# The first units of a two-layer backbone: TensorE's opening steps reordered, weight splits and one gated block moved inside their engines' turns

## The chip, the cores and the metric

One Trainium2 chip, all 8 cores. Each core runs the same program on its own slice of the latent grid (8 of 64 columns, with the neighbours that convolution and attention window need) and on all 256 context tokens. No data passes between cores. The metric is device time in microseconds of the slowest core.

## What is computed

Two layers over 512 latent tokens and 256 context tokens, width 1024. Layer 0 is a gated convolution and an MLP, layer 1 neighbourhood attention and an MLP. Shift, scale and gate come from a conditioning vector by a 1024 x 6144 matrix per layer ("ada"). The part that this change touches:

```python
def modulate(h, shift, scale):
    return h * (1.0 + scale) + shift

def short_conv_mixer(h, w_in, w_conv, w_out):
    b_gate, c_gate, v = jnp.split(h @ w_in, 3, axis=-1)
    return (b_gate * depthwise_conv_centred(c_gate * v, w_conv)) @ w_out

# in reference(), layer 0
sh1, sc1, gt1, sh2, sc2, gt2 = ada_terms(c, ada_w[i], ada_b[i])       # silu(c) @ w + b, split in 6
h = modulate(rmsnorm(x, norm1_g[i]), sh1, sc1)
x = x + gt1 * short_conv_mixer(h, conv_in_w[j], conv_w[j], conv_out_w[j])
x = x + gt2 * squared_relu_mlp(modulate(rmsnorm(x, norm2_g[i]), sh2, sc2), mlp_w1[i], mlp_w2[i])
```

## The kernel before

**Units.** Every weight matrix is cut into 512 KB units. Units 0 to 23 are the input matrix of the convolution, three for each block of 128 channels: role 0 gives c, role 1 gives v, role 2 gives b. Units 24 to 31 (`U_CONV_OUT` on) are its output matrix, units from 32 on (`U_MLP0`) the MLP, and so on to the end. An fp32 product is made of three fast ones: weights and activations are each split into a high part and a rest, and TensorE adds high x high, rest-weight x high and high-weight x rest. For a unit that is 8 blocks `k` x 3 = 24 matmuls (L734, in `narrow_units`).

**Splitting a unit.** ScalarE copies the high part (`split_hi`, tile `w_hi`, L892). VectorE subtracts to get the rest (`split_lo`, tile `w_lo`, L1098), and for units 4 to 23 GpSimd does the first 320 of 1024 columns (L556). There are 4 buffers (`SPLITS`), so `split_hi(u)` waits until TensorE has finished unit `u - 4`. `split_next(u)` is `u + 3`: in the turn of unit `u` ScalarE and VectorE split unit `u + 3`.

**The first four units** (`start`, `FIRST = 4`) run while the activations are still being made. For each `k`: `terms(k)` is 32 small matmuls (L622) that make shift and scale from two ada tiles, the "pair" `k` loaded by DMA (tile `ada_pe`); ScalarE copies them out (`ada_parts`, L929); `sums(k)` is 4 small matmuls (L631); VectorE then makes the scale and the normed block (L1163 to L1175), ScalarE `h_hi` (L934), VectorE `h_lo` (L1179). A list written by hand, `START_STEPS`, says in which order TensorE takes these with the products: `("hi", k, units)` is two matmuls a unit (w_hi with h_hi, w_hi with h_lo), `("lo", k, units)` one (w_lo with h_hi), all at L647. Every engine runs its instructions in program order, so a step whose input isn't there holds all that follow. After `hl_done` of block `k`, VectorE's `first_norm` splits units: 0 and 1 with `k = 0`, then one more with each `k`.

**Turns.** After the start each engine goes through `unit(u)` in order of `u`. On VectorE a turn of role 1 begins with `conv(u)` (tile `conv_u`, L1227 to L1235), and each turn then has `split_lo`, the turn's ada products, and for role 2 at the end `conv(u)` (two taps `conv_y` L1243, then the gated block `conv_g` L1250 and L1252). An ada product (L1112, tile `ada_products`) is a multiply and sum over a 128 x 1024 ada tile that VectorE does for all tiles after the first 16; `ada_per_unit(u)` says how many a turn has. 48 of them must be made before the norm that follows unit 31; each frees part of a 5-tile buffer that the sync engine refills by DMA (`ada_load`, L515), in one queue with the weight loads (`load`, L506). ScalarE makes `g_hi` from the gated block (`gate_hi`, L942), GpSimd `g_lo` (L573). Unit 24 reads the gated block 7, made in turn 23, with its last three matmuls.

Each engine's turns touch these lines: VectorE `unit` L1270, ScalarE `unit` L982, `first_norm` L923 and L1154, the event loops at L1032 and L1386.

Of the kernel before, what the change touches and what calls it, by code (L numbers as in the profile page):

```python
# [56 lines left out]
U_CONV_OUT = U_CONV_IN + 3 * KT  # L57
# [8 lines left out]
AHEAD = 3  # L66
SPLITS = 4
FIRST = 4
# [3 lines left out]

START_STEPS = [("hi", 0, (0,)), ("hi", 0, (1,)), ("terms", 1), ("lo", 0, (0,)), ("sums", 1), ("lo", 0, (1,)),
# [8 lines left out]
for unit in (2, 3):  # L82
# [76 lines left out]
def ada_per_unit(u):  # L159

    if u < U_CONV_OUT:
        return 1 if u % 3 == 2 else 2
    if u < U_MLP0:
        return 1 if u < U_CONV_OUT + 4 else 0
    if u < U_MLP0 + KT:
        return 2
    if u < U_V - 3:
        return 2 if u % 4 == 0 else 1
    return 0
# [115 lines left out]
def build(nc, wts, adas, xh, xk, params, consts, rpb, out):  # L285
# [93 lines left out]
    with ExitStack() as es:  # L379
# [213 lines left out]
        def _(pe):  # L593
            def claim(use):

                before = PLAN[use][3]
                if before is not None:
                    pe.wait_ge(*freed(before))
                return bank(use)

            def start():
# [24 lines left out]
                def sums(k):  # L626

                    dst = bank(("ada", k))
                    pe.wait_ge(parts_set, k + 1)
                    for part in range(2):  # L630
                        mm = pe.matmul(dst[:, 2 * P + 2 * part:2 * P + 2 * part + 2], PARTS[:, k % 2, part * P:(part + 1) * P],  # L631
                                       PICK[:, :], start=True, stop=True, skip_group_check=True)
                    mm.then_inc(sums_mm, 1)
# [6 lines left out]
                inverse_rows(0)  # L640
                sums(0)
                dsts = [claim(("unit", u)) for u in range(FIRST)]

# [235 lines left out]
        def _(act):  # L879
# [102 lines left out]
            def unit(u):  # L982
                split_hi(split_next(u))

# [47 lines left out]
            for ev in EVENTS:  # L1032
                what = ev[0]
                if what == "start":
# [8 lines left out]
                    first_norm()  # L1043
                    split_hi(FIRST)
                    for u in range(FIRST):
# [47 lines left out]
        def _(dve):  # L1093
# [60 lines left out]
            def first_norm():  # L1154
# [4 lines left out]
                for k in range(KT):  # L1159
# [21 lines left out]
                    ins.then_inc(hl_done, 1)  # L1181
                    for u in range(0 if k == 0 else k + 1, min(k + 2, FIRST)):
                        split_lo(u)
                    for op in {KT - 3: (0,), KT - 2: (1,), KT - 1: (2, 3)}.get(k, ()):
# [85 lines left out]
            def unit(u):  # L1270
                if u < U_CONV_OUT and u % 3 == 1:

                    conv(u)
                if u + AHEAD > FIRST:
                    split_lo(split_next(u))
                for op in ada_order(u):
                    ada_product(op)
                if u < U_CONV_OUT:
                    if u % 3 == 2:
                        conv(u)  # L1280
# [105 lines left out]
            for ev in EVENTS:  # L1386
                what = ev[0]
                if what == "start":
# [7 lines left out]
                    dve.wait_ge(pads_set, 1)  # L1396
                    split_lo(FIRST)
                    for u in range(FIRST):
# [191 lines left out]
```

## Time and profile before

| | |
|---|---|
| median of 3 runs | 740.27 us (740.01 to 741.57) |
| the profiled execution's own time | 740.22 us |
| its span on the slowest core (core 1) | 738.3 us |
| spans of the 8 cores | 735.2 to 738.3 us |
| TensorE (PE) matmuls busy | 710.2 us, 96% |
| VectorE (DVE) busy | 448.8 us, 61% |
| ScalarE (ACT) busy | 252.7 us, 34% |
| GpSimd (POOL) busy | 102.7 us, 14% |
| chain that ended last, by engine | PE 73%, DVE 15%, issue 5%, DMA 5% |

Busy times are shares of the whole span; the engine that bounds one stretch can be idle in another. All stretches below are in us from the start of the span of the named core. In a timeline a matmul's length is longer than the distance to the next one, since matmuls overlap in the array: the cost of one is the distance of starts. "L647 w_hi" rows are the start's products, "L734" rows the later units.

### The profile page before, as it was taken

The page shows a single profiled execution, that of the slowest core. Times are in us where ns is not written, and L with a number is a line of the kernel's source. Part 1 is how long each engine was busy: PE and PEld are TensorE (multiplying, and loading weights), DVE is VectorE, ACT ScalarE, POOL GpSimd, SP SyncE. Part 2 cuts the span into 40 slices and gives each one's busy share as a digit, 9 for nine tenths or more (in the row PEclk, how much of TensorE's full clock was granted, in tenths as well). Part 3 has the DMA queues.
Part 4 walks back from the last instruction along what each step waited for, and adds up shares of the span by engine and source line. Part 5 has one row for each costly group of instructions (what it writes and reads, how often), then busy time and mean ns, then how long its engine had stood idle before and what let it go on. Part 6 is the DMA issues. An engine that isn't in the chain of part 4 may idle for free.

```text
span 738.3 us, 9657 instructions; the slowest of 8 cores (735.2 to 738.3 us)
## 1 busy us (share of the span) xinstructions
PE 710.2 (96%) x3658; PEld 584.2 (79%) x3658; DVE 448.8 (61%) x756; ACT 252.7 (34%) x398; POOL 102.7 (14%) x81
## 2 busy tenths in 40 slices
PE   9698999997999999999999999999999999999995
PEld 5477899996978999999999999999877698744332
DVE  4459999998759997567765776666581233330002
ACT  5233333323336532453235322543251333221111
POOL 0002434322002310121012100210020320000000
PEclk9699999998999999999999999999999999999998
DMA  8997558758513777465657898853229871399992
GB/s 249 320 329 249 192 185 255 253 187 263 168 58 87 231 225 229 143 202 168 204 193 216 249 275 239 226 196 115 86 60 315 285 251 58 102 327 341 308 343 103
DMA packets 42957, 156.60 MB, mean 212 GB/s; under 512 B 4768, under 2 KB 5152, under 8 KB 42784
## 3 DMA queue, kind: packets, MB, share of 16 engines
q1 hardware_dynamic: 42768, 155.24, 66.8%
q0 software_dynamic: 144, 0.75, 0.4%
q8 instruction: 29, 0.48, 0.3%
q14 instruction: 16, 0.13, 0.1%
HBM read 155.71 MB, written 0.26 MB: 211 GB/s over the span
## 4 chain that ended last, share of the span: by engine, by line
PE 73%; DVE 15%; issue 5%; DMA 5%; ACT 1%; SPq 1%; POOL 0%; DVEq 0%; ACTq 0%; POOLq 0%
PE ps L734 51%; PE ps L760 8%; DVE ada_products L1112 7%; PE ps L751 6%; DMA raw_w<-wts 2%; DMA ada_pe<-adas 2%; PE ps L647 2%; DVE w_lo L1098 2%; PE ps L766 2%; DVE conv_y L1243 1%; PE ps L622 1%; DVE normed L1203 1%; PE ps L834 1%; PE ps L818 1%; DVE h_lo L1212 1%
## 5 line engine op out<-in xcount | busy, mean ns | idle before, releaser
L734 PE MATMUL ps<-h_hi,w_hi 128*128 128x440 f32 (+1 forms) x480 | 174.4, 366 | 2.9 <-DVE w_lo L1098 2.5
L1098 DVE TENSOR_TENSOR w_lo<-raw_own,w_hi 128x1024 fp32r<-128x1024 f32 (+2 forms) x105 | 135.3, 1291 | 65.4 <-ACT w_hi L892 64.4
L734 PE MATMUL ps<-h_lo,w_hi 128*128 128x440 f32 (+1 forms) x480 | 174.1, 365 | 0.9 <-DVE h_lo L1212 0.3
L1112 DVE CUSTOM_DVE_ANT_0 ada_products<-ada_tiles,silu_rows 128x1024 f32<-128x1024 f32 x128 | 172.5, 1348 | 2.9 <-DVE ada_sums L1112 2.2
L734 PE MATMUL ps<-h_hi,w_lo 128*128 128x440 f32 (+1 forms) x480 | 173.6, 364 | 0.0
L892 ACT ACTIVATE w_hi<-raw_own 128x1024 fp32r<-128x1024 f32 x105 | 109.4, 1051 | 133.4 <-PE ps L734 127.9
L734 PE MATMUL ps<-g_hi,w_hi 128*128 128x440 f32 x320 | 117.1, 366 | 3.8 <-ACT g_hi L942 3.8
L734 PE MATMUL ps<-g_hi,w_lo 128*128 128x440 f32 x320 | 116.9, 365 | 0.0
L734 PE MATMUL ps<-g_lo,w_hi 128*128 128x440 f32 x320 | 116.5, 364 | 0.4 <-POOL g_lo L573 0.4
L734 PEld LDWEIGHTS ps<-h_hi,w_hi 128*128 128x128 f32 x480 | 90.2, 188 | 12.3 <-issue 5.5
L734 PEld LDWEIGHTS ps<-h_lo,w_hi 128*128 128x128 f32 x480 | 89.6, 188 | 9.6 <-DVE h_lo L1212 3.1
L734 PEld LDWEIGHTS ps<-h_hi,w_lo 128*128 128x128 f32 x480 | 90.1, 188 | 6.8 <-issue 0.2
L578 POOL TENSOR_TENSOR g_lo<-relu,g_hi 128x440 fp32r<-128x440 f32 x32 | 41.3, 1291 | 264.4 <-ACT relu L970 264.4
L734 PEld LDWEIGHTS ps<-g_hi,w_hi 128*128 128x128 f32 x320 | 60.7, 190 | 8.2 <-ACT g_hi L942 4.1
L734 PEld LDWEIGHTS ps<-g_lo,w_hi 128*128 128x128 f32 x320 | 60.6, 189 | 5.3 <-POOL g_lo L573 1.0
L734 PEld LDWEIGHTS ps<-g_hi,w_lo 128*128 128x128 f32 x320 | 60.6, 189 | 3.8
L1261 DVE SCALAR_TENSOR_TENSOR x_kept<-ps,ada,x_kept 128x184 f32<-128x184 f32 x80 | 32.0, 441 | 37.8 <-PE ps L734 36.8
L556 POOL TENSOR_TENSOR w_lo<-raw_own,w_hi 128x320 fp32r<-128x320 f32 (+1 forms) x21 | 31.5, 1501 | 90.2 <-ACT w_hi L892 90.1
L967 ACT ACTIVATE relu<-ps 128x440 f32<-128x440 f32 x32 | 17.2, 537 | 70.1 <-PE ps L734 70.1
L1439 DVE COPY sums<-ps 128x512 f32<-128x512 f32 x1 | 0.7, 691 | 66.4 <-PE ps L760 66.4
L766 PEld LDWEIGHTS ps<-consts,sums 128*128 128x128 f32 x96 | 11.5, 191 | 10.3 <-issue 6.5
L915 ACT ACTIVATE h_hi<-normed,ada 128x184 fp32r<-128x184 f32 (+1 forms) x32 | 14.1, 478 | 13.7 <-DVE normed L1203 13.7
(179 smaller groups left out, 664.2 us busy)
## 6 DMA issues: line engine op xcount, KB each, us to landing
raw_own<-wts SPq DMA_DIRECT2D x120, 512.0 KB, 5.4
ada_tiles<-adas SPq DMA_DIRECT2D x80, 512.0 KB, 4.8
ada_pe<-adas SPq DMA_DIRECT2D x16, 512.0 KB, 18.3
raw_w<-wts SPq DMA_DIRECT2D x16, 512.0 KB, 18.2
raw_h<-wts SPq DMA_DIRECT2D x14, 512.0 KB, 15.9
raw_ada<-wts SPq DMA_DIRECT2D x12, 512.0 KB, 9.5
raw_g<-wts SPq DMA_DIRECT2D x9, 512.0 KB, 14.6
raw_x<-wts SPq DMA_DIRECT2D x9, 512.0 KB, 16.9
```

The lines of the kernel that those rows point to most:

```text
L556: pool.tensor_tensor(*lo_parts(u, 0, split_columns(u))).then_inc(lo_pool, 1)
L578: pool.tensor_tensor(GL[:, s, :], AA[:, s % 2, :], GH[:, s, :].bitcast(F32), ALU.subtract).then_inc(g_lo, 1)
L647: mm = pe.matmul(dsts[u][:, 0:TOKH], narrow(split, u)[:, k, :], act_[:, k, :], start=(k == 0 and split is WH and act_ is HH), stop=last)
L734: mm = pe.matmul(dst[:, 0:tok], narrow(split, u)[:, k, :], act_[:, k, 0:tok], start=(k == 0 and pass_ == 0), stop=(k == KT - 1 and pass_ = ...
L751: mm = pe.matmul(bank(("v", half, t))[0:TW, :], h[:, k, t * TW:(t + 1) * TW], wide(split, u)[:, kk, :], start=(k == 0 and pass_ == 0), sto ...
L760: mm = pe.matmul(dst[kk * NQ:(kk + 1) * NQ, :], queries[:, k0 + kk, :], raw[:, kk, :], start=first, stop=last)
L766: mm = pe.matmul(dst[:, j * NQ:(j + 1) * NQ], src(j), STACK, start=True, stop=True, skip_group_check=True)
L892: act.activation(WH[:, u % SPLITS, :], RAWS[PLACE_OF[u][0]][:, :], ACT.Copy).then_inc(hi_done, 1)
L967: act.activation(RR[:, s % 2, :], bank(("unit", u))[:, 0:TOK], ACT.Relu).then_inc(act_free, 1)
L1098: dve.tensor_tensor(*lo_parts(u, split_columns(u), D)).then_inc(lo_done, 1)
L1112: dve.tensor_tensor_reduce(JUNK[:, :], AR[:, n % ADA_SLOTS, :], CB[:, cond, :], 1.0, 0.0, ALU.mult, ALU.add, ACC[:, cond, tile:tile + 1]). ...
L1261: ins = dve.scalar_tensor_tensor(X[:, k, a:b], y[:, a:b], ADA[:, 0, cond, gate + k:gate + k + 1], X[:, k, a:b], ALU.mult, ALU.add)
```

## The change

- `START_STEPS` is rewritten. `terms(1)` moves ahead of the first products: it is now called in `start` straight after `sums(0)`. Later `terms(k)` comes before the products of block `k - 1`, and each `sums(k)` stands behind two units' "hi" steps instead of behind "lo" steps. The number of products, terms and sums is the same. The order of the loads is the same.
- Units 4 to 7: both engines now split unit `u + 4` in the turn of unit `u` for `u < 4`, at the head of ScalarE's turn and ahead of the products in VectorE's. The calls ahead of the loop are gone, and turn 4 splits nothing.
- `first_norm` on VectorE splits unit `k` with block `k` (before: units 0 and 1 with block 0, unit `k + 1` with block `k`).
- VectorE's gated block of unit 23 is made at the head of turn 23, ahead of `split_lo(26)`; the turn has no ada product any more.
- Ada products: turns 0 to 3 have 1 each (before 2, 2, 1, 2), turns 21 to 23 have 1, 1, 0 (before 2, 2, 1), turns 24 to 31 have 2, 2, 1, 1, 1, 1, 1, 1 (before 1, 1, 1, 1, 0, 0, 0, 0). The sum up to the norm after unit 31 is 44 in both, besides the 4 in the start.

```diff
-START_STEPS = [("hi", 0, (0,)), ("hi", 0, (1,)), ("terms", 1), ("lo", 0, (0,)), ("sums", 1), ("lo", 0, (1,)),
-               ("hi", 1, (0, 1)), ("terms", 2), ("lo", 1, (0, 1)), ("sums", 2), ("hi", 0, (2,)), ("hi", 1, (2,)),
-               ("lo", 0, (2,)), ("lo", 1, (2,)), ("hi", 2, (0, 1, 2)), ("terms", 3), ("lo", 2, (0, 1, 2)), ("sums", 3),
-               ("hi", 0, (3,)), ("hi", 1, (3,)), ("hi", 2, (3,)), ("terms", 4), ("lo", 0, (3,)), ("lo", 1, (3,)), ("sums", 4),
-               ("hi", 3), ("terms", 5), ("lo", 2, (3,)), ("lo", 3, (0, 1)), ("sums", 5),
...
+START_STEPS = [("hi", 0, (0,)), ("hi", 0, (1,)), ("sums", 1), ("lo", 0, (0,)), ("terms", 2), ("hi", 1, (0, 1)), ("sums", 2),
+               ("lo", 1, (0,)), ("lo", 0, (1,)), ("lo", 1, (1,)), ("hi", 0, (2,)), ("hi", 1, (2,)), ("terms", 3),
+               ("hi", 2, (0, 1)), ("sums", 3), ("hi", 2, (2,)), ("lo", 2, (0, 1)), ("hi", 0, (3,)), ("hi", 1, (3,)),
+               ("hi", 2, (3,)), ("lo", 0, (2,)), ("terms", 4), ("hi", 3, (0, 1)), ("sums", 4), ("hi", 3, (2, 3)),
+               ("lo", 1, (2,)), ("lo", 2, (2,)), ("lo", 0, (3,)), ("terms", 5), ("hi", 4, (0, 1)), ("sums", 5), ("hi", 4, (2, 3)),
...
 def ada_per_unit(u):
+    if u < FIRST or U_CONV_OUT - 3 <= u < U_CONV_OUT:
+        return 1 if u < U_CONV_OUT - 1 else 0
     if u < U_CONV_OUT:
         return 1 if u % 3 == 2 else 2
     if u < U_MLP0:
-        return 1 if u < U_CONV_OUT + 4 else 0
+        return 2 if u < U_CONV_OUT + 2 else 1
...
                 sums(0)
+                terms(1)
                 dsts = [claim(("unit", u)) for u in range(FIRST)]
...
             def unit(u):
-                split_hi(split_next(u))
+                split_hi(u + FIRST if u < FIRST else split_next(u))
...
-                    split_hi(FIRST)
                     for u in range(FIRST):
                         unit(u)
...
-                    for u in range(0 if k == 0 else k + 1, min(k + 2, FIRST)):
-                        split_lo(u)
+                    if k < FIRST:
+                        split_lo(k)
...
             def unit(u):
-                if u < U_CONV_OUT and u % 3 == 1:
+                if u < U_CONV_OUT and (u % 3 == 1 or u == U_CONV_OUT - 1):
 
                     conv(u)
-                if u + AHEAD > FIRST:
+                if u < FIRST:
+                    split_lo(u + FIRST)
+                elif u > FIRST:
                     split_lo(split_next(u))
                 for op in ada_order(u):
                     ada_product(op)
                 if u < U_CONV_OUT:
-                    if u % 3 == 2:
+                    if u % 3 == 2 and u < U_CONV_OUT - 1:
                         conv(u)
...
-                    split_lo(FIRST)
                     for u in range(FIRST):
                         unit(u)
```

## Rows read from the trace of the kernel before

**Rows 1.** TensorE's waits on core 1 over the whole span: total, times, longest.

```profile
PE ps L734 <- ACT g_hi L942: 3.8, 1, 3.8
...
PE ps L622 <- DMA ada_pe<-adas: 3.1, 2, 2.5
PE ps L734 <- DVE w_lo L1098: 2.5, 2, 2.1
```

**Rows 2.** TensorE's timeline on core 1, 15 to 85 us: start, length, idle before.

```profile
24.46 1.93 PE L622 MATMUL ps<-ada_pe,silu_c 128*32 128x128 f32 x32 [2.50 <-DMA ada_pe<-adas]
...
29.91 1.10 PE L647 MATMUL ps<-h_hi,w_hi 128*128 128x456 f32 x2 [1.42 <-ACT h_hi L934]
...
47.16 1.08 PE L622 MATMUL ps<-ada_pe,silu_c 128*32 128x128 f32 x32
...
64.15 0.45 PE L734 MATMUL ps<-h_hi,w_hi 128*128 128x456 f32 x1 [0.40 <-DVE w_lo L1098]
...
71.48 0.44 PE L734 MATMUL ps<-h_hi,w_hi 128*128 128x456 f32 x1 [2.14 <-DVE w_lo L1098]
```

**Rows 3.** The sync engine's issue of pair 2's second tile, core 1.

```profile
9.12 0.73 SPq L521 DMA_DIRECT2D ada_pe<-adas  x1
```

**Rows 4.** The DMA view of that same issue: size, us to landing.

```profile
ada_pe<-adas SPq DMA_DIRECT2D x1, 512.0 KB, 19.4
```

**Rows 5.** Stretches of core 1: busy by engine, granted clock, DMA share, GB/s.

```profile
38.00:40.00 2.00, 2.00 (x15) 1.49 (x17) 1.42 (x2) 0.28 (x1) 0.00 (x0) 0.67 1.01 379
95.00:105.00 10.00, 10.00 (x50) 9.08 (x50) 9.84 (x15) 4.33 (x6) 3.38 (x3) 1.00 0.71 212
172.00:173.00 1.00, 0.00 (x0) 0.00 (x0) 0.93 (x3) 0.00 (x0) 0.00 (x0) 0.71 0.89 365
179.00:180.00 1.00, 1.00 (x6) 0.93 (x5) 1.00 (x2) 0.00 (x0) 0.00 (x0) 0.87 0.38 71
```

**Rows 6.** TensorE's timeline on core 0, 28 to 30 us.

```profile
29.04 1.10 PE L647 MATMUL ps<-h_hi,w_hi 128*128 128x456 f32 x2 [1.42 <-ACT h_hi L934]
```

**Rows 7.** A stretch of core 0 at the clock's return.

```profile
32.00:33.00 1.00, 1.00 (x19) 0.52 (x11) 0.00 (x0) 0.38 (x1) 0.00 (x0) 0.99 1.01 287
```

**Rows 8.** VectorE's timeline on core 1, 60 to 85 us.

```profile
69.92 1.42 DVE L1098 TENSOR_TENSOR w_lo<-raw_own,w_hi 128x704 fp32r<-128x704 f32 x1
71.26 1.89 DVE L1112 CUSTOM_DVE_ANT_0 ada_products<-ada_tiles,silu_rows 128x1024 f32<-128x1024 f32 x1
...
79.87 0.35 DVE L1227 TENSOR_TENSOR conv_u<-ps,conv_c 128x200 f32<-128x200 f32 x1
...
80.71 0.88 DVE L1098 TENSOR_TENSOR w_lo<-raw_own,w_hi 128x704 fp32r<-128x704 f32 x1
```

**Rows 9.** TensorE's timeline on core 1, 158 to 196 us.

```profile
174.28 0.73 PE L734 MATMUL ps<-g_hi,w_hi 128*128 128x440 f32 x1 [3.78 <-ACT g_hi L942]
...
175.78 0.73 PE L734 MATMUL ps<-g_lo,w_hi 128*128 128x440 f32 x1 [0.41 <-POOL g_lo L573]
```

**Rows 10.** VectorE's timeline on core 1, 148 to 196 us.

```profile
163.41 1.23 DVE L1112 CUSTOM_DVE_ANT_0 ada_products<-ada_tiles,silu_rows 128x1024 f32<-128x1024 f32 x1 [0.15 <-DVE ada_sums L1112]
...
169.08 1.23 DVE L1098 TENSOR_TENSOR w_lo<-raw_own,w_hi 128x1024 fp32r<-128x1024 f32 x1
...
173.21 0.41 DVE L1252 TENSOR_TENSOR conv_g<-ps,conv_y 128x256 f32<-128x256 f32 x1
```

**Rows 11.** ScalarE's timeline on core 1, 60 to 196 us.

```profile
89.86 1.04 ACT L892 ACTIVATE w_hi<-raw_own 128x1024 fp32r<-128x1024 f32 x1
...
166.12 1.99 ACT L892 ACTIVATE w_hi<-raw_own 128x1024 fp32r<-128x1024 f32 x2
173.65 0.57 ACT L942 ACTIVATE g_hi<-conv_g 128x440 fp32r<-128x440 f32 x1 [5.54 <-DVE conv_g L1252]
```

**Rows 12.** GpSimd's timeline on core 1, 55 to 196 us.

```profile
174.30 1.43 POOL L573 TENSOR_TENSOR g_lo<-conv_g,g_hi 128x440 fp32r<-128x440 f32 x1 [12.14 <-ACT g_hi L942]
```

**Rows 13.** The sync engine's timeline on core 1, weight load of unit 10.

```profile
66.94 0.36 SPq L506 DMA_DIRECT2D raw_own<-wts  x1
```

7 rows, old and new, of the table START_STEPS are left out of this document.

## The prediction

> **What bounds the kernel now.** Three views, in this order. First TensorE's waits over the whole span [rows 1]. TensorE is busy for 96% of it, so only a wait or a slow clock of TensorE itself can be worth anything, and the reader sees a list of few and short ones. Two of them lie in stretches that the change rewrites, one at the gated block (3.8 us, once) and two for the rests of weight units (2.5 us). Second, TensorE's timeline says where they are: 2.14 us ahead of unit 5 and 0.40 ahead of unit 4 [rows 2], 3.78 and 0.41 us inside unit 24 [rows 9]. Third, the granted clock by stretch: it is 0.5 from early in the start until shortly after 39 us (0.67 over 38 to 40), and it falls again during the wait of unit 24 (0.71 over 172 to 173) and is back at about 179.3 (0.87 over 179 to 180) [rows 5]. So the long wait costs twice, once while it lasts and once afterwards. At the full clock TensorE does 50 matmuls in 10 us [rows 5], 0.20 us each, and 0.40 at half.
>
> Everything else in the rewritten stretches is work: a unit is 24 matmuls, 4.9 us, and between unit 5 and unit 24 TensorE waits for nothing.
>
> **Part 1: the start, up to unit 4.** Same 96 product matmuls, same terms and sums. On core 1 `terms(1)` began at 24.46 because pair 1 landed then [rows 2]; the changed order begins it at the same moment, since the loads are unchanged. Four product matmuls that before ran while TensorE waited for that pair (units 0 and 1, block 0) now come behind it, at half clock: 4 x 0.40 = 1.6 us lost. Against that, the 1.42 us idle at 29.91, the wait for `h_hi` of block 1 [rows 2], is covered: between `sums(1)` and the first product of block 1 there now stands `terms(2)`, 1.9 us at half clock, and its pair is there in time. By issue and landing it arrives at 9.12 + 19.4 = 28.5 [rows 3, 4], and TensorE reaches it at 24.46 + 1.93 (terms) + 1.6 (four products) + 0.8 (sums, twice the 0.4 of full clock) + 0.4 (one "lo") = 29.2. With an equal clock the two nearly cancel: -0.2 us. The wait of 0.40 ahead of unit 4 stays, since VectorE still makes two ada products between the last `h_lo` and this unit's rest.
>
> What is left is the clock. On core 1 it came back at 39.3, 9.4 us after the first burst that no longer had a hole in it (29.91). Now TensorE works without a hole from 24.46. On core 0 the burst that began at 29.04 [rows 6] was at the full clock by 32.0 [rows 7], 3.0 us later. If the same happened from the second stretch of work in the new order, at 29.2, the clock would be back at 32.2: 7.1 us earlier, worth 7.1/2 = 3.5 us. The other end is 0, if it returns at 39.3 as before; the nearest core to the slowest is nearer to that. I take the middle, 1.8 us, and keep both ends. Sum of part 1: 1.8 - 0.2 = 1.6 us gained, bounds -0.5 to 3.5.
>
> The Trainium skill (TensorE: Matmul & The Clock Gate, section "Part 1: The HAM clock gate") says that the array is throttled by default and that sustained matmul work releases it shortly after it begins, at a point that varies from run to run. By that rule alone part 1 would stand at its upper end, about 3.3 us. The same section speaks against the change too, for idle time throttles, and the new order is idle from the end of `sums(0)` until pair 1 has come. The trace of core 1 agrees with the second half and only partly with the first: the clock was at half when `terms(1)` ran (1.93 us against 1.08 at full clock, rows 2), and it stayed there for 14.8 us of nearly steady work.
>
> **Part 2: units 5 to 7.** Before, VectorE made the rest of unit 5 in turn 2, behind four ada products and the convolution of unit 1: it started at 69.92 and ended at 71.3 [rows 8], and unit 5 began at 71.48. Now it is in turn 1, behind one product and the convolution. Two products of 1.2 to 1.9 us [rows 8, 10] plus the one moved behind go from in front of it, 3.7 us at least, so it ends at 67.6 on the old clock of core 1, and TensorE leaves unit 4 at 64.15 + 4.9 = 69.1. ScalarE's copy for it needs only TensorE's end of unit 1, which is before unit 4 starts. The wait of 2.14 us goes whole. What is late next? Units 6 and 7: each has one product of at most 1.9 us and one split of 1.4 in front of it, and the two taps and the gated block of turn 2, about 2.2 us. From 67.6 that is 1.9 + 1.4 = 70.9 for unit 6 (needed at 74.0) and 1.9 + 2.2 + 1.4 = 76.4 for unit 7 (needed at 78.9). Before, unit 7's rest ended at 80.71 + 0.88 = 81.59 [rows 8] and its unit began at 81.74, so here the margin grows from 0.15 us to over 2. GpSimd's share of unit 7 stands behind its `g_lo` of block 0, which is some 1.5 us more, still inside. Gain of part 2: 2.1 us, bounds 1.0 (another 1.1 lost to a late unit 7) to 2.2.
>
> **Part 3: the gated block of unit 23.** In VectorE's timeline the reader sees it finished at 173.21 + 0.41 = 173.6 [rows 10], `g_hi` starts at 173.65 [rows 11] and TensorE goes on at 174.28 [rows 9]. Ahead of it stood the second ada product of turn 21 (163.41, 1.23 us and its gap, 1.4), the second one of turn 22 (1.4), the rest of unit 26 (169.08, 1.13 until the next instruction starts) and turn 23's product (1.3) [rows 10]. All four go from in front: 5.2 us, and the block is done at 168.4. ScalarE comes to it when it has copied unit 27, which waits for TensorE's end of unit 23. Unit 24's first 21 matmuls end at 174.28 - 3.78 = 170.5, so unit 23 ended at 170.5 - 21 x 0.20 = 166.3, and the copy is done at 167.3 (before, two copies in a row ended at 168.1 [rows 11]). `g_hi` is thus done at 168.9, and `g_lo` 1.43 us later [rows 12], at 170.4. TensorE asks for the first at 170.5 and for the second at 170.9. Both waits go: 3.78 + 0.41 = 4.2 us. With no hole the clock has no reason to fall: from 174.28 to 179.3 TensorE worked 5.0 us at half clock less the 0.41 of waiting, and gets half of 4.6 back, 2.3 us. Sum 6.5 us.
>
> All this holds if VectorE is no later against TensorE than before. TensorE comes 1.6 + 2.1 = 3.7 us earlier. VectorE has three ada products fewer ahead of turn 4 (7 before, 4 now), 3 x 1.2 to 1.9 us = 3.6 to 5.7 (those beside GpSimd's splits are the long ones), and starts its turns 1.6 us earlier itself: 5.2 to 7.3 us. It was 10.5 us behind TensorE in turn 4 (`conv_u` at 79.87, unit 4 done at 69.3) [rows 8], and now is less. Lower bound of part 3: if a wait of 2 us stays and the clock still falls, 6.5 - 2 - 2.3 = 2.2. Upper: 7.0, for a core where the clock stayed low longer.
>
> **The moved products.** Ten are made in turns 24 to 31 where there were four. Six times 1.2 us on VectorE in 8 turns of 4.9 us each, in which it idles at the residual until TensorE has ended the unit; they come before that wait and hide in it. Cost 0; uncovered it would be at most the one product of turn 31, 1.2 us.
>
> **The sum.** 1.6 + 2.1 + 6.5 = 10.2 us. From unit 32 on nothing differs: TensorE leads, every buffer is handed on by its progress, and the rest is shifted. Span 738.3 - 10.2 = 728.1; around it lie 740.22 - 738.3 = 1.9 us, so **730.0 us**. The profiled execution and the median of the runs, 740.27, are 0.05 apart, so nothing is added.
>
> **The rivals.**
>
> *The start gains nothing, the rest does* (22%). The clock comes back as late as before, perhaps because a hole opens between `sums(1)` and pair 2 on a core that is early. For: 0.2 us is lost at equal clock. Against: the hole at 29.91 is gone. 740.2 - (-0.2 + 2.1 + 6.5) = 731.8.
>
> *The wait of unit 24 moves to its next releaser* (13%). If VectorE's lag isn't shortened, or ScalarE's copy of unit 27 lands behind a late end of unit 23, `g_lo` arrives 2 us late and the clock drops again: part 3 gives 2.2. For: the margin of `g_lo` is only 0.5 us. 740.2 - (1.6 + 2.1 + 2.2) = 734.3.
>
> *The start gains its upper end* (12%). 3.3 + 2.1 + 6.5 = 11.9: 728.3.
>
> *The weight loads come late* (4%), the case of the other sign. The sync engine's queue holds both kinds of loads in order, and `ada_load` waits for products that now come later: the load of unit 10 stood at 66.94 [rows 13], right behind an ada load that waits for product 5, which moves from turn 0 to turn 1, and product 7 from turn 1 to turn 3. Each of the units 10 to 23 would then wait for its weights. It decides against the change where 14 units lose over 10.2/14 = 0.73 us each. Against: ScalarE needs unit 10 at 89.86 [rows 11], 23 us after the issue, while the order moves it by some 5 us. At 1.0 us a unit: 740.2 - 10.2 + 14 = 744.
>
> The forecast itself has 49%. What a measurement of this kernel can tell from no change is about 0.2%, 1.5 us. Faster by more needs only one of parts 2 and 3 to work: 0.94; within: 0.02; slower: 0.04. The range takes in the first three cases and both ends of the clock: 727.0 to 734.5.
>
> **What would show it.** In TensorE's waits of the changed kernel the line from `conv_g`/`g_hi` (3.8) is gone or under 0.5, and `w_lo` has 0.4 left in place of 2.5. The clock is 1.0 in every stretch from the start's end until the norm after unit 31. Unit 5 begins 4.9 us after unit 4. `terms(1)` and `terms(2)` carry the only waits for DMA, and unit 4 begins at about 62.5 in place of 64.15. The number would be wrong if the half clock lasted to 39 on the slowest core, if ScalarE waits for weights in turns 7 to 20, or if a wait for `g_lo` over 1 us shows in unit 24.

## The result and the profile after

The changed kernel took 730.15 us (median of three runs, 729.46 to 731.10), the kernel before 740.34 us beside it: a ratio of 0.986, with an interval of 0.984 to 0.988. The forecast was 730.0 us with a range of 727.0 to 734.5. The profiled execution took 730.15 us, 10.07 less than that of before (740.22). Disturbed runs, in which the cores of a die ran longer at a lower clock, are left out of every time and ratio here (a fourth run of the changed kernel took 804.25 us, and with it the median would be 730.62).

First the cores of the changed kernel: span and mean granted clock of each.

```profile
core 1: 725.2 us, clock 0.986
core 2: 728.3 us, clock 0.988
...
core 5: 722.6 us, clock 0.989
...
core 7: 728.2 us, clock 0.985
```

The forecast followed core 1, the slowest before at 738.3 us. It is not the slowest any more: it gained 13.1 us, while core 2 went from 736.3 to 728.3. So the right number needs a second reading, by core. Read as a mean over the eight cores, from the starts of the same instructions in both traces:

```
us from the span's start         before                 after                 gained
unit 4 begins                     62.80 (61.6 to 64.1)    61.64 (60.3 to 63.1)    1.16
unit 4 to the norm after unit 31 147.45 (146.9 to 148.1) 137.72 on every core    9.73
from that norm to the end        526.61                  526.16                  0.45
span                             736.86                  725.51                 11.35
```

Most of the gain lies in the middle row, which holds parts 2 and 3, and there every core of the changed kernel is alike. The start gave little, and unevenly: core 1 went from 64.15 [rows 2] to 61.16, core 2 only from 63.18 to 63.12.

TensorE's waits in the changed kernel, over the whole span of core 2 (total, times, longest), which answer to [rows 1]:

```profile
PE ps L623 <- DMA ada_pe<-adas: 5.4, 1, 5.4
PE ps L720 <- DVE squares_queries L1349: 3.5, 2, 3.1
PE ps L649 <- ACT h_hi L936: 3.1, 2, 2.6
PE ps L762 <- DMA raw_w<-wts: 1.6, 5, 0.7
```

The two lines that parts 2 and 3 were to remove are gone: no `g_hi`, no `w_lo` of 2.1. The third line is the surprise, a wait of 2.6 us for an `h_hi` in the start. TensorE's timeline of the same core shows where it is (start, length, idle before); the rows answer to [rows 2]:

```profile
24.23 1.93 PE L623 MATMUL ps<-ada_pe,silu_c 128*32 128x128 f32 x32 [5.41 <-DMA ada_pe<-adas]
...
28.57 1.08 PE L623 MATMUL ps<-ada_pe,silu_c 128*32 128x128 f32 x32
30.20 0.65 PE L649 MATMUL ps<-h_hi,w_hi 128*128 128x456 f32 x2 [0.55 <-ACT h_hi L936]
...
53.74 0.65 PE L649 MATMUL ps<-h_hi,w_hi 128*128 128x456 f32 x2 [2.60 <-ACT h_hi L936]
...
63.12 0.44 PE L736 MATMUL ps<-h_hi,w_hi 128*128 128x456 f32 x1
```

`terms(1)` waits for its pair, as before, and is at half clock (1.93 us). `terms(2)` takes 1.08 us: full clock from 28 on, with no hole ahead of it. At the full clock it is too short to cover the wait for `h_hi` of block 1 whole, and 0.55 us of the 1.42 are left at 30.20. Then comes a hole at 53.74, at block 6. TensorE's wait is for ScalarE, which waits for VectorE. VectorE's timeline of core 2 gives the cause, and what became of [rows 8] and [rows 10]:

```profile
50.53 1.23 DVE L1113 CUSTOM_DVE_ANT_0 ada_products<-ada_tiles,silu_rows 128x1024 f32<-128x1024 f32 x1 [3.04 <-DMA ada_tiles<-adas]
...
52.24 0.81 DVE L1176 SCALAR_TENSOR_TENSOR normed<-x_with_neighbours,scale_terms,ps 128x200 f32<-128x200 f32 x2
...
65.55 0.88 DVE L1099 TENSOR_TENSOR w_lo<-raw_own,w_hi 128x704 fp32r<-128x704 f32 x1
...
162.91 0.42 DVE L1253 TENSOR_TENSOR conv_g<-ps,conv_y 128x256 f32<-128x256 f32 x1
```

VectorE stood 3.04 us at ada product 0, whose tile had not landed, and behind it in VectorE's order is the norm of block 6. The sync engine's queue on that core shows the issue, and the DMA view its size and the time to landing:

```profile
31.75 3.03 SPq L516 DMA_DIRECT2D ada_tiles<-adas  x2
```

```profile
ada_tiles<-adas SPq DMA_DIRECT2D x2, 512.0 KB, 18.7
```

31.75 + 18.7 = 50.45 us, and the product begins at 50.53: when its tile has landed. The same wait is there on all cores, 0 to 7: 2.12, 0.17, 3.04, 1.90, 0.66, 1.67, 3.11 and 2.81 us. It is shortest on core 1, the one that I followed.

On core 2 the hole cost twice. Stretches of core 2 (busy and count of TensorE, its weight loads, VectorE, ScalarE, GpSimd; granted clock; DMA share; GB/s):

```profile
27.00:28.00 1.00, 1.00 (x7) 0.92 (x5) 0.00 (x0) 0.00 (x0) 0.00 (x0) 0.71 0.94 311
53.00:54.00 1.00, 0.26 (x1) 0.29 (x2) 0.42 (x3) 0.87 (x3) 0.00 (x0) 1.00 1.02 344
55.00:56.00 1.00, 1.00 (x6) 0.95 (x6) 0.60 (x2) 0.00 (x0) 0.00 (x0) 0.50 1.03 340
57.00:58.00 1.00, 1.00 (x4) 0.85 (x4) 0.42 (x3) 0.90 (x2) 0.00 (x0) 0.50 1.10 344
58.00:59.00 1.00, 1.00 (x6) 0.89 (x5) 1.00 (x3) 0.00 (x0) 0.00 (x0) 0.85 0.91 315
```

The clock came back at 27.6 (0.71 over 27 to 28), where before it was half until 34.6 on this core and 39.3 on core 1 [rows 5]. Then it fell again after the hole, from about 55 to 58.3. What the start won there it lost here. So it went on cores 2, 6 and 7, with holes of 2.4 to 2.7 us at block 6; on cores 0, 3 and 5, with holes of 1.2 to 1.7 us, the clock held.

The end of unit 23 in the changed kernel, core 2: ScalarE's and GpSimd's timelines, for [rows 11] and [rows 12], and TensorE's with the first matmul of unit 24 and the two that read `g_hi` and `g_lo` of the last block.

```profile
163.61 0.56 ACT L944 ACTIVATE g_hi<-conv_g 128x440 fp32r<-128x440 f32 x1
```

```profile
164.24 1.20 POOL L574 TENSOR_TENSOR g_lo<-conv_g,g_hi 128x440 fp32r<-128x440 f32 x1 [7.51 <-ACT g_hi L944]
```

```profile
162.38 0.36 PE L736 MATMUL ps<-g_hi,w_hi 128*128 128x440 f32 x1
...
166.59 0.36 PE L736 MATMUL ps<-g_hi,w_hi 128*128 128x440 f32 x1
...
166.99 0.36 PE L736 MATMUL ps<-g_lo,w_hi 128*128 128x440 f32 x1
```

`g_hi` is done at 164.2 and `g_lo` at 165.4; TensorE asks for them at 166.6 and 167.0. The margins are 2.4 and 1.55 us, and they are so on every core. (Units 4 to 23 take 4.96 us each, those from 24 on 4.81.)

### The profile page after: what moved, and what is told of

Read it like the earlier page. It is cut to its first block, busy times and chain, and to the rows that moved or that the text cites. A ratio compares the mean times of both kernels' runs of the same rounds, so it can differ in the third digit from the quotient of the medians.

```text
span 728.2 us, 9661 instructions; the slowest of 8 cores (722.6 to 728.3 us)
## 1 busy us (share of the span) xinstructions
PE 706.0 (97%) x3658; PEld 583.2 (80%) x3658; DVE 448.0 (62%) x756; ACT 252.8 (35%) x398; POOL 101.7 (14%) x81
## 4 chain that ended last, share of the span: by engine, by line
PE 86%; DMA 5%; SPq 4%; DVE 3%; ACT 1%; issue 1%; DVEq 0%; ACTq 0%
PE ps L736 65%; PE ps L762 8%; PE ps L753 6%; SPq L522 3%; DMA raw_w<-wts 3%; DMA ada_tiles<-adas 3%; PE ps L768 2%; PE ps L649 1%; DVE normed L1204 1%; PE ps L836 1%; PE ps L820 1%; DVE h_lo L1213 1%; PE ps L680 1%; SPq L507 1%; PE ps L826 0%
## 6 DMA issues: line engine op xcount, KB each, us to landing
raw_w<-wts SPq DMA_DIRECT2D x16, 512.0 KB, 18.7
```

## The experiments

They ran on two chips, which I call the second and the third, with the kernel before beside them. On the second chip the kernel before itself took 748.6 to 757.0 us, and the last stage, behind the norm of the queries, ran some 13 us longer in every kernel on several cores (91.6 us in place of 78.4). The granted clock shows why: on those cores it was 0.81 in this stage (on cores 4 and 5 of the first kernel below from 528 us on), as here on core 4 of the kernel with the old gated block.

```profile
660.00:730.00 70.00, 70.00 (x288) 26.08 (x284) 0.00 (x0) 10.38 (x23) 0.00 (x0) 0.81 0.78 260
```

On core 0 of the same execution it was 1.00 over 660 to 718. For this chip I judge by stretches that end before that stage. "Unit 4" is the mean start of unit 4 over the cores, "middle" the mean from it to the norm after unit 31.

**The old start with the rest of the change** (second chip).

```diff
-START_STEPS = [("hi", 0, (0,)), ("hi", 0, (1,)), ("sums", 1), ...   # the order of the change
+START_STEPS = [("hi", 0, (0,)), ("hi", 0, (1,)), ("terms", 1), ...  # the order of before
-                terms(1)                                            # after sums(0)
-                    if k < FIRST:
-                        split_lo(k)
+                    for u in range(0 if k == 0 else k + 1, min(k + 2, FIRST)):
+                        split_lo(u)
```

> The changed kernel with its start put back: the old list of TensorE's steps, terms(1) back in its old place, VectorE's splits of units 0 to 3 as before. Theory (the start gained what the forecast said, 1.6 us, less a new wait of about 2 us that stands in the changed trace): unit 4 begins some 1.2 us later than in the changed kernel, 62.8 us as a mean over the cores against 61.6, and the time is 731.8. TensorE's wait for h_hi of block 6 (1.2 to 2.7 us in the changed kernel) is gone, the hole ahead of block 1 (1.42) is back. Rival (the start gave nothing that reaches the end, all of the gain is parts 2 and 3): 730.6, within 0.5.

Measured: 738.4 to 747.6 us, ratio 0.986 (0.982 to 0.991). Unit 4 at 61.5, middle 137.7 as in the changed kernel. The two kernels below, which have the new start, reach unit 4 on the same chip at 60.4 and 60.9. So the new start is worth 0.7 to 1.1 us here, a little less than the 1.2 expected, and the middle owes it nothing.

**The old place of the rests of units 5 to 7, with the old products of turns 0 to 3** (second chip).

```diff
-                split_hi(u + FIRST if u < FIRST else split_next(u))
+                split_hi(split_next(u))
-                if u < FIRST:
-                    split_lo(u + FIRST)
-                elif u > FIRST:
+                if u + AHEAD > FIRST:
                     split_lo(split_next(u))
...
+    if u < FIRST:
+        return (2, 2, 1, 2)[u]
```

(unit 4's splits back ahead of the loop, and the counts of turns 24 to 31 back to 1 x7, 0)

> The changed kernel with the splits of units 5 to 7 put back at their old places, and 2, 2, 1, 2 ada products in turns 0 to 3 (7 in place of 10 then follow in turns 24 to 31). Theory (part 2 is worth one wait of 2.1 us): a wait of 2.1 us for w_lo ahead of unit 5 is back and the time is 732.7. Rival (VectorE's lag carries on, and so the gated block of unit 23 is late again too): over 1 us of waiting in unit 24 as well, the clock falls there, and the time is 735 or more.

Measured: 742.4 and 742.8 us, ratio 0.991 (0.988 to 0.994); middle 141.6 (140.7 to 142.5), 3.9 more than 137.7. That is neither the 2.1 of the theory nor the rival, since no wait came back in unit 24. TensorE's waits on its core 6, then the timeline rows and a stretch of the same core:

```profile
PE ps L738 <- DVE w_lo L1102: 2.5, 2, 2.1
```

```profile
67.80 0.45 PE L738 MATMUL ps<-h_hi,w_hi 128*128 128x456 f32 x1 [2.12 <-DVE w_lo L1102]
```

```profile
70.00:71.00 1.00, 1.00 (x4) 0.85 (x4) 0.93 (x3) 0.00 (x0) 0.00 (x0) 0.50 1.00 373
```

and of its core 2, where the same wait stood:

```profile
67.44 0.44 PE L738 MATMUL ps<-h_hi,w_hi 128*128 128x456 f32 x1 [2.15 <-DVE w_lo L1102]
```

```profile
68.00:69.00 1.00, 1.00 (x7) 0.90 (x6) 1.00 (x1) 0.00 (x0) 0.03 (x1) 1.00 0.87 360
```

Waits of 2.12 and 2.15 us: after the one the clock is 0.50 for some 3.4 us, after the other it stays 1.00. It fell on 6 of 8 cores, not on cores 0 and 2. These two give the price of the wait alone: a middle of 140.7, 3.0 us more than in the changed kernel. On cores 4, 5 and 6, with a wait of the same length and a fall, the middle is 141.7, so the fall costs another 1.0 us. Unit 5 itself takes 6.6 us in place of 4.96 there, 1.6 more, but TensorE then comes later to units 6 to 8 and 24 and doesn't stand the small waits that it has on cores 0 and 2, the longest 0.27 us ahead of unit 7.

That was in the trace of before too, on cores that I did not read. Its core 5, at unit 5, by timeline and by stretch:

```profile
68.95 0.45 PE L734 MATMUL ps<-h_hi,w_hi 128*128 128x456 f32 x1 [2.14 <-DVE w_lo L1098]
```

```profile
70.00:71.00 1.00, 1.00 (x4) 0.86 (x4) 1.00 (x3) 0.00 (x0) 0.00 (x0) 0.50 1.42 389
```

Cores 0, 3, 5 and 7 show this fall, cores 1, 2, 4 and 6 do not.

**The old gated block of unit 23** (second chip).

```diff
-                if u < U_CONV_OUT and (u % 3 == 1 or u == U_CONV_OUT - 1):
+                if u < U_CONV_OUT and u % 3 == 1:
-                    if u % 3 == 2 and u < U_CONV_OUT - 1:
+                    if u % 3 == 2:
...
+    if U_CONV_OUT - 3 <= u < U_CONV_OUT:
+        return (2, 2, 1)[u - U_CONV_OUT + 3]
...
+        return (1, 1, 1, 1, 1, 1, 1, 0)[u - U_CONV_OUT]
```

> The changed kernel with part 3 put back: the gated block of unit 23 at the end of its turn, 2, 2, 1 ada products in turns 21 to 23. Theory (the wait and the slow clock behind it are worth 6.5 us): a wait for g_hi of 2.5 to 3.8 us in unit 24, a granted clock of 0.5 for 3 to 7 us behind it, 737.1 us. Rival (VectorE is less far behind now, so the wait is under 2 us and the clock holds): 732.5.

Measured: 743.9 to 745.9 us, ratio 0.991 (0.981 to 1.001); middle 142.96 (142.7 to 143.9), 5.2 more. TensorE's timeline on its core 3:

```profile
165.87 0.47 PE L738 MATMUL ps<-g_hi,w_hi 128*128 128x440 f32 x1 [2.04 <-ACT g_hi L946]
...
167.37 0.47 PE L738 MATMUL ps<-g_lo,w_hi 128*128 128x440 f32 x1 [0.84 <-POOL g_lo L576]
```

and a stretch of it:

```profile
168.00:169.00 1.00, 1.00 (x5) 0.92 (x4) 0.86 (x4) 0.99 (x1) 0.85 (x2) 0.56 0.00 0
169.00:170.00 1.00, 1.00 (x4) 0.89 (x4) 1.00 (x2) 0.57 (x1) 0.00 (x0) 0.50 0.81 119
```

The wait for `g_hi` is 2.04 us where it was 3.78 [rows 9], that for `g_lo` 0.84 where it was 0.41, and the clock falls after them on all eight cores: a shorter wait than the theory had, and a fall that the rival did not have. The two put-backs (this kernel and the one before it) together are 3.9 + 5.2 = 9.1 of the 9.7 us of the middle, so the two parts are nearly additive and hold nearly the whole of it.

**Place and counts of part 3, each alone** (third chip): the first undoes only the place of the gated block (the first four lines of the diff above), the second only the counts (its last three).

> The changed kernel with only the place of unit 23's gated block put back to the end of its turn; the ada products of turns 21 to 23 stay at 1, 1, 0. In the run with all of part 3 put back, unit 4 to the norm took 143.0 us against 137.7. Theory (by the forecast's sum the split of unit 26 and the product of turn 23 were 2.4 of the 5.2 us in front of the block; the product is gone either way, so 1.1 us is left in front): no wait over 0.5 us in unit 24 and the clock holds, 137.7 to 138.2, same time as the changed kernel. Rival (the place is what decides): a wait of 1 us or more and in some cores the half clock, 140 or more.

> The changed kernel with only the ada products of turns 21 to 23 put back to 2, 2, 1 (7 in turns 24 to 31); the gated block of unit 23 stays at the head of its turn. Theory (two products of 1.4 us each stay in front, the product and the split of turn 23 don't; VectorE was 1.3 us early in the forecast's sum): the block comes 1 to 2 us late for g_lo, unit 4 to the norm takes 138.5 to 139.5, the clock falls on no core or on few. Rival (VectorE has caught up with TensorE by turn 22, so the second products hide): 137.7.

Measured: with the old place the middle is 137.7, the same as with the new one (727.41 us). With the old counts it is 138.9 on all cores, 1.2 more (728.13 us). TensorE's timeline on core 3 of the second:

```profile
165.36 0.47 PE L738 MATMUL ps<-g_lo,w_hi 128*128 128x440 f32 x1 [0.83 <-POOL g_lo L576]
```

One wait of 0.83 us is left and the clock holds. Both runs came out as their theories said. So the two halves of part 3 cover for each other: the new place alone takes away 4.1 of the 5.2 us, the new counts alone all of them. VectorE's rows say why. Counted from the start of unit 24, the gated block was ready at 5.75 us with all of part 3 undone, at 3.5 with the new place alone, at 1.95 with the new counts alone and at 0.94 in the changed kernel. At 1.95 `g_lo` still came 0.5 us before TensorE asked, at 3.5 it came 0.8 us after. The forecast took "5.2 us from in front"; the 3.8 of the counts were enough, and the place of the block then adds margin, not time.

**The changed kernel again, unedited** (third chip).

> The changed kernel itself, unedited, as the reference for the three beside it on the same chip. Unit 4 begins at 60.5 to 61.6 us as a mean over the cores, every core has a wait of 0 to 3 us for h_hi of block 6 behind VectorE's product 0, and no wait over 0.5 us lies between unit 4 and the norm after unit 31. About 730 us.

Measured: 727.31 us against 739.03 for before, ratio 0.985 (0.983 to 0.986); unit 4 at 60.8, waits for `h_hi` of block 6 of 0.60 to 2.16 us on 7 of 8 cores. The stretches came as expected, the time 2.7 us under the 730 expected: both kernels are a little faster on this chip than on the first. It is the base of what follows.

**Product 0 one block later** (second chip). If VectorE's stand at ada product 0 is what holds up the start, then a product 0 behind block 6 removes it. The products of the start go from 4 to 3, and turn 0 makes two.

```diff
-ADA_START = 4
+ADA_START = 3
...
+    if u == 0:
+        return 2
...
-                    for op in {KT - 3: (0,), KT - 2: (1,), KT - 1: (2, 3)}.get(k, ()):
+                    for op in {KT - 2: (0,), KT - 1: (1, 2)}.get(k, ()):
```

> The changed kernel with the first ada products one block later in the start (product 0 with block 6, products 1 and 2 with block 7, product 3 in turn 0 behind the split of unit 4). Theory (in the changed start VectorE stands up to 3 us at product 0 until its tile has come by DMA, and TensorE's wait for h_hi of block 6 follows from it): that wait is gone on every core, unit 4 begins at 60.3 as a mean over the cores in place of 61.6, and the time is 729.0. Rival (the loads of the pairs or VectorE's own work per block bound the start anyway): unit 4 at 61.3 or later, 730.5.

Measured: 736.5 and 745.7 us, ratio 0.989 (0.963 to 1.016), which alone says nothing. The stretches do: unit 4 at 59.1 (57.8 to 62.0) where the two kernels with the unedited start had 60.4 and 60.9, and no core waits for `h_hi` at block 6. Its VectorE timeline, core 2:

```profile
49.08 0.82 DVE L1182 SCALAR_TENSOR_TENSOR h_lo<-normed,ada,h_hi 128x200 fp32r<-128x200 f32 x2 [0.58 <-ACT h_hi L938]
49.82 1.22 DVE L1115 CUSTOM_DVE_ANT_0 ada_products<-ada_tiles,silu_rows 128x1024 f32<-128x1024 f32 x1
```

The product is behind the `h_lo` of block 6 and finds its tile there. TensorE still stands 0.53 us ahead of unit 4 for its `w_lo`, against 0.40.

**The same with the old start** (third chip): the edit above and the first experiment's together. It asks what the order of steps is worth when nothing on VectorE covers it.

> The product of the ada tile one block later in the start, as in the run before with that edit (unit 4 at 59.1 as a mean over the cores), but with the old list of TensorE's steps and terms(1) at its old place. Theory (the reorder of the steps is worth something once the tile no longer holds it: two holes of 1.4 and 0.75 us gone and the clock back earlier): unit 4 begins at 61.5 here, 2.4 us later than with the new steps, and the time is 2.4 us above that of the new steps with the same edit. Rival (moving the product is all, the order of the steps is worth nothing): unit 4 at 59.1 to 59.6.

Measured: 728.53 us, ratio 0.987 (0.985 to 0.989), unit 4 at 61.8. TensorE's timeline of its core 4 has the holes of the old order again:

```profile
28.78 1.10 PE L651 MATMUL ps<-h_hi,w_hi 128*128 128x456 f32 x2 [1.41 <-ACT h_hi L938]
...
36.22 0.85 PE L651 MATMUL ps<-h_hi,w_hi 128*128 128x456 f32 x3 [0.75 <-ACT h_hi L938]
```

Unit 4 at 61.8 against 58.8 in the next kernel and 59.1 in the one before: with product 0 out of the way the new order is worth 2.7 to 3.0 us, as its theory said (2.4). Neither comparison is clean, since the 59.1 is from the second chip and the 58.8 has the tiles' order changed too. With product 0 in its place the new order is worth about 1. (The old start doesn't care where product 0 is: unit 4 at 61.5 with it early, on the second chip, and at 61.8 with it late, on the third.)

**Product 0 later and its tiles earlier** (third chip): the edit of product 0, and the two `ada_load(n)` issued ahead of the tables and of unit 4's load.

```diff
+            for n in range(2):
+                ada_load(n)
...
-            for n in range(ADA_START // 2):
-                ada_load(n)
```

> The changed kernel with the ada product one block later, and the first two ada tiles loaded ahead of the tables and of unit 4. Theory (with the product one block later the tile is there in time on every core, so its load order no longer matters): unit 4 at 59.1 as a mean, as with the product alone. Rival (on the cores that come earliest it is still the tile): unit 4 at 58.5, and the earliest cores gain.

Measured: 726.27 us, ratio 0.984 (0.982 to 0.985), unit 4 at 58.8: 2.1 earlier than in the unedited kernel, of which the time shows 1.0. It lies between the theory (59.1) and the rival (58.5), so the earlier load adds little to the later product; TensorE's waits are now for the pairs (0.4 to 1.27 us) behind the first one.

**Matmuls that keep the clock** (third chip). In the changed kernel `terms(1)` runs at half clock behind a stand of TensorE of 3.6 to 5.4 us. Here five matmuls of ones, whose results nobody reads, stand between `sums(0)` and `terms(1)`, on top of the edit of product 0.

```diff
+                for _ in range(5):
+                    pe.matmul(dsts[3][:, :], ONES[:, :], free(ONES[:, 0:1], [[0, 4], [1, P]]), start=True, stop=True,
+                              skip_group_check=True)
                 terms(1)
```

> The changed kernel with the ada product one block later, and five matmuls of ones (512 columns, 0.86 us each at full clock) put into the bank of unit 3 between sums(0) and terms(1), where TensorE is idle for 4 to 6 us. Their result is overwritten. Theory (the half clock at the head of the start comes from this idle stretch and costs half its length): the granted clock is 1.0 on every core from 18 us on, terms(1) takes 1.08 us in place of 1.93, unit 4 begins at 57.5 as a mean and within 1 us of it on every core (without the matmuls 57.8 to 62.0), and the slowest core gains 2 us or more. Rival (then the pairs' arrival is what holds TensorE, so holes open ahead of terms(2) to terms(4), the clock falls all the same): unit 4 at 59 with holes of 1 to 2 us ahead of these.

Measured: 726.05 us, ratio 0.983 (0.981 to 0.985), unit 4 at 58.6. TensorE's timeline of core 2 (its first row is the five matmuls, of which each shows as two records), and one stretch of it:

```profile
17.61 4.54 PE L647 MATMUL ps<-ones 128*128 128x512 f32 x10
22.07 1.08 PE L625 MATMUL ps<-ada_pe,silu_c 128*32 128x128 f32 x32
...
26.99 1.08 PE L625 MATMUL ps<-ada_pe,silu_c 128*32 128x128 f32 x32 [2.16 <-DMA ada_pe<-adas]
...
32.30 1.08 PE L625 MATMUL ps<-ada_pe,silu_c 128*32 128x128 f32 x32 [1.32 <-DMA ada_pe<-adas]
```

```profile
18.00:40.00 22.00, 18.52 (x192) 13.66 (x191) 12.88 (x29) 7.99 (x16) 0.00 (x0) 1.00 1.01 338
```

All terms take 1.08 us and the clock is 1.00 from 18 to 40 us; it is so on 6 of 8 cores, and on cores 0 and 4 it fell between about 28 and 35. So the idle time ahead of `terms(1)` is why the start ran at half clock. But the time hardly moves, and unit 4 is at 58.6, nearer to the rival's 59 than to the 57.5 of the theory: 726.05 us is hardly apart from the 726.27 above, and the runs of the two kernels overlap. TensorE gets through sooner and waits 2.16 and 1.32 us for pairs 2 and 3, which come by DMA engines that are busy all the time (1.01, 338 GB/s).

**The same with the earlier tiles, and then with pair 2 ahead of unit 2** (third chip). If the pairs' arrival is what holds the start now, their order in the queue should matter.

```diff
-START_LOADS = [("pair", 0), ("unit", 0), ("unit", 1), ("pair", 1), ("unit", 2), ("pair", 2), ("unit", 3)]
+START_LOADS = [("pair", 0), ("unit", 0), ("unit", 1), ("pair", 1), ("pair", 2), ("unit", 2), ("unit", 3)]
```

> The changed kernel with the ada product one block later, the first two ada tiles loaded ahead of the tables and unit 4, and the five matmuls of ones ahead of terms(1). Theory (after the tile the pairs' arrival sets the start on the cores whose clock is full; the matmuls help the slowest cores alone): unit 4 at 58.6 as a mean, no core over 60.6, 726.0. Rival (matmuls and tile order add up): unit 4 at 57.8 or earlier as a mean.

> The kernel beside it with pair 2 loaded ahead of unit 2. Theory (with a full clock TensorE waits 1.3 to 2.2 us for pair 2): that wait shrinks by 1.5 us, the time the 512 KB take, unit 4 begins 0.5 to 1.5 us earlier, and the time is 725.2. Rival (pair 3, pair 4 and VectorE's work per block then hold the same end): only the wait moves, unit 4 within 0.3 us of the kernel beside it.

Measured: 726.22 us (ratio 0.978, 0.969 to 0.987) and 724.63 us (ratio 0.976, 0.967 to 0.984), with unit 4 at 58.7 (58.6 expected, though core 0 at 61.05 is over the 60.6 that no core was to pass) and 57.5. The kernel before ranged from 737.8 to 747.4 us beside them, so these ratios are not to be set against those above; the two times are, since they ran beside each other and their runs do not overlap. TensorE's timeline of core 3 of the second:

```profile
26.99 0.65 PE L654 MATMUL ps<-h_hi,w_hi 128*128 128x456 f32 x2 [0.68 <-ACT h_hi L941]
...
31.46 1.08 PE L625 MATMUL ps<-ada_pe,silu_c 128*32 128x128 f32 x32 [1.06 <-DMA ada_pe<-adas]
...
57.38 0.44 PE L741 MATMUL ps<-h_hi,w_hi 128*128 128x456 f32 x1 [0.52 <-DVE w_lo L1104]
```

The wait for pair 2 is gone on this core (0.25 to 0.63 us on the three that keep one) and 1.06 is left for pair 3. Unit 4 came 1.2 us earlier, within what the theory gave, but mostly by way of the clock. In the kernel without the swap it fell at the wait for pair 2 on cores 0, 4 and 7, and with the swap on none. On cores 1, 2, 3 and 6, where it held in both, unit 4 moved from 57.8 to 57.5 in the mean, which is what the rival said.

This is the fastest kernel of the study: 2.7 us (0.4%) below the changed kernel on that chip, and no two runs of the two overlap (723.75 to 725.14 against 726.92 to 727.72), though these two ran at different times.

## Why the prediction came out

**The total.** 10.2 us were forecast and 10.07 measured between the two profiled executions. The terms under it were not that good. On core 1, on which the sum was worked out, the start gave 3.0 us (forecast 1.6) and the middle 9.4 (forecast 2.1 + 6.5 = 8.6): 12.4 in all. The slowest core was another one afterwards, with a later start and a longer end. So 730.0 is close by luck: two terms too small were made up for by a core that I did not follow. A mean over the cores, 11.35 gained, is the fairer measure.

**Part 1, 1.6 us in bounds of -0.5 to 3.5: the sign right, one step missed.** Mean 1.2 on the first chip and 0.7 to 1.1 on the second. (By the forecast's own terms the ends are 0 and 3.5 less 0.2, so -0.2 to 3.3; it widened them a little.) The step on the hole and pair 2 was right: pair 2 was there in time, and the hole of 1.42 us [rows 2] is covered, but for 0.55 us on core 2. The step on the clock was right in kind: it came back earlier on every core, at 27.6 to 35.8 us in place of 32.0 to 39.3. The step that failed is the one that took everything up to unit 4 to follow TensorE. I wrote that `terms(1)` and `terms(2)` would carry the only waits for DMA. But a TensorE that comes earlier meets VectorE's ada product 0, which cannot begin before its tile lands, at 50.5 on core 2. Moving that product gave another 1.3 to 2.1 us at unit 4, and the reorder by itself was then worth 2.7 to 3.0. The signs were in the trace of before, on cores 0 and 7, where the same product already stood 0.63 and 1.11 us for its tile; on core 1 it did not stand at all. The remaining wait ahead of unit 4 was forecast to stay at 0.40; it did on core 1 and is absent on some cores that had waited at block 6.

The Trainium skill (TensorE: Matmul & The Clock Gate, section "Part 1: The HAM clock gate") says that how many slow matmuls stand ahead of the full clock varies between runs of one kernel. The traces agree: core 2 of the changed kernel came back to full clock at 27.6 us in the execution above and at 32.2 us in that on the third chip, and the eight cores of one execution anywhere from 27.6 to 35.8 us.

**Part 2, 2.1 us in bounds of 1.0 to 2.2: the mechanism right, the size wrong and outside its bounds.** The rest of unit 5 ended at 66.4 on core 2, 1.7 us before TensorE came to it (forecast 1.5); unit 5 follows unit 4 without a wait, and units 6 and 7 were never late. The put-back cost 3.9. Two terms were too small. The wait alone, where the clock held, is 3.0 us in the put-back and was 2.7 on core 1 of the kernel before, where units 4 to 7 took 22.6 us against 19.9 after: 2.3 for the hole with its restart, and 0.4 in units 5 to 7, of which 0.27 are a wait ahead of unit 7. I had read that TensorE waits for nothing behind unit 5. And the clock: I charged no fall, since on core 1 there was none; on half the cores of before there was one, at a net 1.0 to 1.2 us. The upper bound of 2.2 had room for neither, though part 3 of the same forecast charged a fall of the clock to a wait of 3.8 us.

**Part 3, 6.5 us in bounds of 2.2 to 7.0: right on core 1, less beside part 2.** The steps came true: `g_hi` and `g_lo` were ready before TensorE asked, `g_lo` by 1.55 us (forecast 0.5). On core 1 units 24 and 25 took 16.3 us before and 9.6 after: 6.7 us gained. Undone by itself part 3 costs 5.2, not 6.5, because with part 2 in place VectorE is less far behind (the gated block is ready 5.75 us into unit 24, not 7.5 as on core 1 before) and the wait is 2.0 us, not 3.8; and on the cores of before whose clock had fallen at unit 5 this wait was 2.5 to 2.8 us already. What the forecast did not see is that the halves of part 3 cover for each other: undoing the place costs nothing, undoing the counts 1.2. Whether the two halves of part 2, the place of the splits and the products of turns 0 to 3, do so too was not tested.

**The moved products, 0: right.** With ten of them in turns 24 to 31, each of the units 24 to 31 takes 4.81 us on every core, the length that units 26 to 31 had before with four, and TensorE has no wait there. The weight loads came in time: no unit from 10 to 23 waited, and the rival of 744 fell.

**The rivals.** The start that gains nothing (731.8) was the nearest; the mechanism was not the one named, a clock that comes back late, but one on another engine with about the same effect. The upper end of the start (728.3) needed a start without VectorE's stand at product 0, which the experiments had and the change did not. The `g_lo` wait over 1 us, the third rival, did not show.

## What to carry to other kernels

Work out the sum on every core's rows, not on the slowest alone: an event that happens on half of the cores (here a fall of the clock, or a stand for a tile) is not in the slowest core's rows, and the slowest core changes with the edit. A wait of TensorE is to be priced with what its clock does afterwards, at both possibilities. When TensorE is made to run ahead, list what every other engine does in program order before its next product to TensorE, with the landing time of each of its loads.

## What the runs showed of the hardware

Waits of the same length on TensorE left the clock at full on one core and halved it for 3.4 us on another (2.15 and 2.12 us, above), in the same execution. The shortest wait that a fall followed is 1.38 us, on core 3 of the changed kernel on the third chip; waits of 1.45 and 1.66 us at the same block left it at full on cores 3 and 0 on the first.

```profile
52.45 0.65 PE L649 MATMUL ps<-h_hi,w_hi 128*128 128x456 f32 x2 [1.38 <-ACT h_hi L936]
```

```profile
55.00:56.00 1.00, 1.00 (x4) 0.89 (x3) 0.72 (x2) 0.64 (x2) 0.00 (x0) 0.50 1.04 320
```

Between unit 4 and the norm after unit 31, no fall came after waits of 0.83 us or less alone.

Five matmuls of ones in the place of a stand of several us kept the array at 1.00 on 6 of 8 cores; on cores 0 and 4 it fell later, behind waits of 1.94 and 2.05 us for pair 2. The Trainium skill (TensorE: Matmul & The Clock Gate, section "Part 1: The HAM clock gate") says that activity is what releases the throttle; the trace agrees, since nobody read these results and `terms(1)` still went from 1.93 to 1.08 us.

Why these two lost the clock and cores 2, 3 and 7 did not, with waits of 2.16, 2.06 and 2.17 us at the same place, was not settled. Neither was what took the clock to 0.81 in the last stage on the second chip: it came and went by pairs of cores, in the kernel with product 0 one block later on cores 2 to 5 alone.
